# Two neighbouring keys to a partition: another layout for the pages of a latent cache

## The chip, the cores and the metric

The kernel runs on one core of one Trainium2 chip. Its metric is the device time of one launch in microseconds. A launch takes about 5.27 ms, and every engine of the core has work in it: TensorE (PE; its weight loads are PEld), VectorE (DVE), ScalarE (ACT), GpSimd (POOL), SyncE (SP, which here only issues transfers), and the core's 16 DMA engines.

## The reference, cut to what matters

One inference step of a decoder layer for a prompt group of 1024 tokens and a sample group of 8 sequences with 4 new tokens each. The change lies in the sample group's latent attention. Each sequence has 64 pages of 128 cached rows; a row is one key, 256 numbers of latent and 32 of rotated position, 288 numbers of 4 bytes. A page table says which page of the pool comes where.

```python
def one(args):
    qs, rn, pt = args
    past = cache[pt].reshape(-1, MLA_DIM)            # 8192 rows of 288
    keys = jnp.concatenate([past, rn], axis=0)
    s = jnp.einsum('thc,kc->htk', qs, keys).astype(jnp.float32) * MLA_SCALE
    allowed = jnp.arange(P + T)[None, :] <= P + jnp.arange(T)[:, None]
    s = jnp.where(allowed, s, NEG_INF)
    p = jax.nn.softmax(s, axis=-1)
    return jnp.einsum('htk,kc->thc', p.astype(keys.dtype), keys[:, :KV_LORA])
```

All old keys are allowed, and the softmax and the sum run over all of them, so the order in which the old keys stand does not matter.

The largest part of the step is another one: a retrieval of 128 experts for each token. For every token 128 rows of `peer_u` and 128 rows of `peer_v` (1024 numbers, 4096 bytes each) are fetched from the chip's main memory by index.

## The kernel before, in words

The first 1353 us project, turn and attend for the prompt, stage by stage. From then on `peer_experts` runs. From 1811 us POOL gathers rows of `peer_u` into the tiles `peer_ub` (L2415) and rows of `peer_v` into `peer_vb` (L2434), 128 rows of 4096 bytes to a gather, one row to a partition. DVE multiplies each `peer_ub` tile with the token's row (L2533), PE sums each `peer_vb` tile into `peer_acc` (L2655). A turn is four gathers of each kind. `peer_ub` has a ring of two turns: POOL may issue the gathers of turn n when DVE has dotted turn n-2. The ring of `peer_vb` works in the same way with PE.

Other work is woven into these turns: the second part of the prompt's layer first, then `sample_latent_streams` (the function that is changed), then `sample_window_streams`, then the sample group's own end. Each gives an engine a stream of steps with a due time in turns, and the streams of an engine are merged by due time when the program is built. The engines run that order as it stands.

`sample_latent_streams` works in 64 chunks, 32 for sequences 0 to 3 and 32 for sequences 4 to 7. A chunk takes two pages (PG = 2) of each of four sequences (RB = 4), so it loads eight pages into one of four buffers `kv`; in the trace these lie in the tile `peer_arena`. `load_pages` reads a page number from the table and issues one transfer for each page (L1177). SP issues the pages of sequences 0 and 1 of the chunk, ACT those of 2 and 3, page g = 0 first, then page g = 1, and both wait first for the same event: PE has used the buffer four chunks ago (`attended`). The transfers are issued 2.4 chunk periods before the chunk is due.

Of a chunk that has landed, DVE copies the rotary parts together (`krot`), PE turns the keys block by block, 128 keys to a block (`turn`, L1234 and L1237), DVE and ACT copy the turned keys from PE's two banks (L1422 and L1349), PE makes the scores of the chunk (L1249, L1252), ACT the exponents, PE turns these and sums the values (`weigh`, L1270), and DVE adds up. In `turn` and in `weigh` a block is `kv[u][:, bb, g, ...]`: all 128 partitions at one g.

Of the kernel before, what the change touches and what calls it, by code (L numbers as in the profile page):

```python
# [15 lines left out]
ds = bass.ds  # L16

P = 128
# [1100 lines left out]
def sample_latent_streams(nc, a, r, table, sb, banks, sems, start, per, before):  # L1119
# [4 lines left out]

    PG, RB = 2, 4
    W = PG * P
    NC = N_PAGES // PG
    ROUNDS = DB // RB
    CHUNKS = ROUNDS * NC
    QR = H_MLA * DT  # L1130
# [8 lines left out]
    kv = [sb(f"kv{u}", [P, RB, PG, ROW]) for u in range(KB)]  # L1139
    krot = sb("krot", [P, PG, RB, ROPE])  # L1140
    kT_all, kp = sb("kT", [P, RB, 2, W]), sb("kp", [P, W])
    kT = [kT_all[:, bb, :, :] for bb in range(RB)]
# [4 lines left out]
    lc, l = sb("lc", [P, 1]), sb("l", [P, 1])  # L1147
    p, pT = sb("p", [P, W]), sb("pT", [P, PG, P])
    lat, latT = sb("lat", [P, KV_LORA]), sb("latT", [P, 2, H_MLA, RB * DT])
# [6 lines left out]
    kv_loaded = sems(" ".join(f"kv_loaded{u}" for u in range(KB)), 0)  # L1156
    turned, copied = (s.turned0, s.turned1), (s.copied0, s.copied1)
    N_LOADED = 16 * (9 + DB)

    ST = NC + 1  # L1160
    begin = lambda q: start + per * q + (q // NC) * 2 * per

# [5 lines left out]
    def load_pages(eng, q, seqs):  # L1168
        rd, n, u = q // NC, q % NC, q % KB
        pages = [(bb, g, eng.value_load(table[0:1, (rd * RB + bb) * N_PAGES + n * PG + g:(rd * RB + bb) * N_PAGES + n * PG + g + 1],  # L1170
                                        min_val=0, max_val=POOL_PAGES - 1)) for bb in seqs for g in range(PG)]
        if q >= KB:
            eng.wait_ge(s.attended, (q - KB) // NC * ST + (q - KB) % NC + 1)
        elif q == KB - 1:
            eng.wait_ge(s.w_turned, 4)
        for bb, g, page in pages:
            eng.dma_start(kv[u][:, bb, g, :], a.cache_mla[ds(page, 1), :, :].squeeze(0)).then_inc(kv_loaded[u], 16)  # L1177

    def sync(sp):
        yield start - 6 * per  # L1180
        for sem, value in before:
            sp.wait_ge(sem, value)
        for dst, src in (
            (table[:, :], a.page_table),
            (w, a.w_kv_up.rearrange("(k p) (h c) -> p k h c", p=P, h=H_MLA)),
            *[(wuv[:, k, :, :], a.w_kv_up[k * P:(k + 1) * P, :].rearrange("p (h c) -> p h c", h=H_MLA)[:, :, NOPE:]) for k in range(2)],
            (qn[:, :, :], a.qT[0:NOPE, :, SEQ:SEQ + NS]),
            (qp[:, :, :], a.qT[NOPE:QK, :, SEQ:SEQ + NS]),
            *[(rn[rd], a.rows[SEQ + rd * RB * DT:SEQ + (rd + 1) * RB * DT, 0:KV_LORA].rearrange("(b t) c -> t b c", t=DT))
              for rd in range(ROUNDS)],  # L1190
            (mnew[:, :], a.mask_new),
        ):
            sp.dma_start(dst, src).then_inc(s.loaded, 16)
        with nc.allow_non_contiguous_dma("the new tokens' rotary keys, turned: 32 x 32 numbers"):
            for b in range(DB):
                at = b % RB * ROPE
                sp.dma_start(kpn[b // RB][at:at + ROPE, :], a.rows[SEQ + b * DT:SEQ + (b + 1) * DT, KV_LORA:ROW].rearrange("t c -> c t")
                             ).then_inc(s.loaded, 16)
        yield start - 3 * per
        sp.wait_ge(s.loaded, N_LOADED)  # L1200
        for q in range(CHUNKS):
            for bb in range(RB // 2):
                yield begin(q) - 2.4 * per + 0.2 * bb * per
                load_pages(sp, q, [bb])

    def tensor(pe):
# [33 lines left out]
        def scores(q):  # L1240
            rd = q // NC
            done = (q + 1) * UNITS
            pe.wait_ge(copied[0], (done + 1) // 2)
            pe.wait_ge(copied[1], done // 2)
            if q == 0:
                pe.wait_ge(s.q_ready, 2 + DB)
            if q:
                pe.wait_ge(s.probs_ready, rd * ST + q % NC)
            pe.matmul(psc[:, 0:W], qrot[rd][:, :, :, :].rearrange("p b h t -> p (b h t)"), kp[:, :], start=True, stop=False)  # L1249
            for k in range(2):  # L1250
                for bb in range(RB):
                    mm = pe.matmul(psc[bb * QR:(bb + 1) * QR, 0:W], qlat[:, k, rd * RB + bb, :, :].rearrange("p h t -> p (h t)"),  # L1252
                                   kT[bb][:, k, :], start=False, stop=(k == 1))
            mm.then_inc(s.scores_ready, 1)
# [80 lines left out]
    def scalar(act):  # L1335
        def copies():
            for q in range(CHUNKS):
                for i in range(UNITS):
# [9 lines left out]
                    dst = kp[:, :] if i == 0 else kT[(i - 1) // 2][:, (i - 1) % 2, :]  # L1348
                    act.copy(dst, bank[b][:, 0:W]).then_inc(copied[b], 1)  # L1349

        def exponents():
            for rd in range(ROUNDS):
                for n in range(ST):
# [9 lines left out]
                    if n < NC:  # L1363
                        act.activation(p, psc[:, 0:W], ACT.Exp, bias=nb[1 - n % 2][:, :], scale=MLA_SCALE,
                                       accum_out=lc[:, :]).then_inc(s.probs_ready, 1)
# [12 lines left out]
        def pages():  # L1378
            yield start - 3 * per
            act.wait_ge(s.loaded, N_LOADED)  # L1380
            for q in range(CHUNKS):
                for bb in range(RB // 2, RB):
                    yield begin(q) - 2.4 * per + 0.2 * (bb - RB // 2) * per
                    load_pages(act, q, [bb])
# [889 lines left out]
def peer_experts(nc, a, r):  # L2274
# [14 lines left out]
    with ctx:  # L2289
# [36 lines left out]
        half, half_h, half_xn, half_scores = prompt_tail_streams(nc, a, r, carved(arena), (*banks[0], *banks[1:]), prefixed("half_"),  # L2326
                                                                 (-100 * UNIT, -41 * UNIT, -31 * UNIT, 3 * UNIT), UNIT)
        latent, latent_done = sample_latent_streams(nc, a, r, table, carved(arena), banks, prefixed("smla_"), 76 * UNIT, 1.2 * UNIT, half_scores[NTP // 2])
        window, window_done = sample_window_streams(nc, a, r, carved(arena), banks, prefixed("swin_"), 160 * UNIT, 0.6 * UNIT, latent_done)
        tail, tail_s = sample_tail_streams(nc, a, r, carved(arena), banks, prefixed("tail_"), 203 * UNIT, 0.15 * UNIT, window_done)  # L2330
# [579 lines left out]
```

## Time and profile before

| what | us |
|---|---|
| three runs of the kernel | 5268.97, 5270.25, 5271.53 |
| their median | 5270.25 |
| the profiled execution's own time | 5276.93 |
| its span, first to last instruction | 5275.3 |

The profiled execution is 6.7 us (0.13%) above the median of the other runs, and 1.6 us of it lie around the span. Mean granted clock of TensorE over the span: 0.779 of full speed.

How to read it: the profile names stretches of the span in microseconds from its start. DMA share is the mean busy share of the 16 DMA engines as their packets' times add up; since packets overlap a little, it can pass 1. Queue q0 carries what POOL issues (the gathers), q1 what SP issues, q10 what ACT issues. A packet is one contiguous piece; each transfer adds 16 packets of 4 bytes that count its end. The latent attention's pages are issued from 2591 to 3696 us.

### The profile page before, as it was taken

The page shows a single profiled execution, that of the slowest core. Times are in us where ns is not written, and L with a number is a line of the kernel's source. Part 1 is how long each engine was busy: PE and PEld are TensorE (multiplying, and loading weights), DVE is VectorE, ACT ScalarE, POOL GpSimd, SP SyncE. Part 2 cuts the span into 40 slices and gives each one's busy share as a digit, 9 for nine tenths or more (in the row PEclk, how much of TensorE's full clock was granted, in tenths as well). Part 3 has the DMA queues.
Part 4 walks back from the last instruction along what each step waited for, and adds up shares of the span by engine and source line. Part 5 has one row for each costly group of instructions (what it writes and reads, how often), then busy time and mean ns, then how long its engine had stood idle before and what let it go on. Part 6 is the DMA issues. An engine that isn't in the chain of part 4 may idle for free.

```text
span 5275.3 us, 51934 instructions
## 1 busy us (share of the span) xinstructions
PE 3295.0 (62%) x16372; PEld 1574.0 (30%) x16372; DVE 2496.8 (47%) x5985; ACT 582.4 (11%) x1547; POOL 2106.5 (40%) x2221
## 2 busy tenths in 40 slices
PE   6699646797798798667366665666432363433335
PEld 3355335575345443223122222222100141100000
DVE  2011334545111587554566666565675653556520
ACT  1000122322001001000011211211100010000000
POOL 0000100100000145665655555555565554677766
PEclk8899877998898899888578787777655656655667
DMA  5912533202424599999999999999899999999999
GB/s 195 315 58 73 194 115 111 69 24 57 128 68 160 196 338 335 405 410 387 380 386 367 382 377 365 378 377 375 314 411 377 408 410 417 407 401 409 398 372 365
DMA packets 666319, 1544.92 MB, mean 293 GB/s; under 512 B 71737, under 2 KB 351769, under 8 KB 663690
## 3 DMA queue, kind: packets, MB, share of 16 engines
q0 software_dynamic: 305664, 1110.68, 53.9%
q1 hardware_dynamic: 305466, 329.21, 18.9%
q10 hardware_dynamic: 54960, 102.27, 5.7%
q8 instruction: 109, 1.79, 0.1%
q14 instruction: 120, 0.98, 0.1%
HBM read 1472.92 MB, written 117.67 MB: 302 GB/s over the span
## 4 chain that ended last, share of the span: by engine, by line
PE 20%; DMA 18%; DVE 16%; POOL 10%; issue 6%; SPq 3%; ACT 1%; ACTq 0%; DVEq 0%; POOLq 0%
DVE peer_ub L2533 11%; DMA peer_ub<-in_peer_u,peer_eid 10%; PE peer_acc L2655 6%; POOL peer_ub L2415 5%; POOL peer_vb L2434 4%; PE peer_bank L2105 3%; DMA peer_vb<-in_peer_v,peer_eidT 3%; PE peer_bank L2159 3%; PE peer_bank L1237 2%; PE peer_bank L2133 2%; SPq L1545 1%; DMA peer_arena<-in_w_peer_q 1%; PE peer_ptu L1270 1%; DMA peer_arena<-in_cache_dil 1%; DMA peer_arena<-in_w_out 1%
## 5 line engine op out<-in xcount | busy, mean ns | idle before, releaser
L2415 POOL DMA_INDIRECT peer_ub<-in_peer_u,peer_eid x1024 | 993.1, 970 | 1406.4 <-DVE peer_act_in L2533 665.2
L2533 DVE CUSTOM_DVE_ANT_0 peer_ub<-peer_ub,peer_xp 128x1024 f32<-128x1024 f32 x1056 | 1225.7, 1217 | 628.7 <-DMA peer_ub<-in_peer_u,peer_eid 586.4
L2655 PE MATMUL peer_acc<-peer_vb,peer_Z 128*32 128x512 f32 x4000 | 782.3, 924 | 915.6 <-DMA peer_vb<-in_peer_v,peer_eidT 911.1
L2434 POOL DMA_INDIRECT peer_vb<-in_peer_v,peer_eidT x1000 | 969.3, 969 | 429.7 <-issue 278.2
L2655 PEld LDWEIGHTS peer_acc<-peer_vb,peer_Z 128*32 128x32 f32 x4000 | 141.8, 147 | 1390.1 <-DMA peer_vb<-in_peer_v,peer_eidT 1032.8
L268 PE MATMUL proj_acc<-w_in,xT 128*128 128x436 f32 x1152 | 426.7, 533 | 45.0 <-DMA w_in<-in_w_in 41.7
L2105 PE MATMUL peer_bank<-peer_arena 128*128 128x512 f32 x768 | 353.2, 614 | 76.5 <-issue 29.5
L1237 PE MATMUL peer_bank<-ident,peer_arena 128*128 128x128 f32 x1024 | 215.4, 318 | 213.2 <-DVE peer_arena L1422 164.2
L268 PEld LDWEIGHTS proj_acc<-w_in,xT 128*128 128x128 f32 x1152 | 220.2, 192 | 251.3 <-issue 246.2
L488 POOL TENSOR_TENSOR lat_ytmp<-lat_y,lat_ytab 128x192 f32<-128x192 f32 x36 | 21.3, 592 | 642.5 <-DMA lat_ytab<-in_rope_dil 640.4
L2159 PE MATMUL peer_bank<-peer_arena 128*128 128x128 f32 (+2 forms) x768 | 245.8, 476 | 17.9 <-DMA peer_arena<-in_w_peer_q 17.9
L287 DVE COPY proj_o<-proj_acc 128x436 f32<-128x436 f32 x72 | 44.1, 612 | 428.5 <-PE proj_acc L268 428.5
L1349 ACT COPY peer_arena<-peer_bank 128x256 f32<-128x256 f32 x384 | 134.4, 374 | 904.1 <-PE peer_bank L1234 505.4
L2105 PEld LDWEIGHTS peer_bank<-peer_arena 128*128 128x128 f32 x768 | 150.6, 198 | 271.7 <-issue 271.6
L1237 PEld LDWEIGHTS peer_bank<-ident,peer_arena 128*128 128x128 f32 x1024 | 123.4, 156 | 340.5 <-DVE peer_arena L1422 174.4
L1422 DVE COPY peer_arena<-peer_bank 128x256 f32<-128x256 f32 x192 | 81.2, 423 | 290.2 <-PE peer_bank L1237 289.9
L2159 PEld LDWEIGHTS peer_bank<-peer_arena 128*128 128x128 f32 x768 | 132.1, 202 | 124.8 <-issue 73.2
L2438 POOL MEMSET peer_Z<- 128x4096 f32 x1 | 3.5, 3512 | 329.6 <-POOLq L2816 329.6
L2133 PE MATMUL peer_bank<-peer_arena 128*128 128x512 f32 x256 | 118.6, 621 | 21.0 <-DMA peer_arena<-in_w_out 21.0
L1249 PE MATMUL peer_psc<-peer_arena 128*128 128x256 f32 x128 | 56.6, 532 | 94.7 <-DVE peer_arena L1422 48.5
L2558 DVE TENSOR_TENSOR peer_h<-peer_acc,peer_h 128x512 f32<-128x512 f32 x18 | 11.6, 685 | 194.6 <-PE peer_acc L2655 194.6
L1252 PE MATMUL peer_psc<-peer_arena 128*32 128x256 f32 x1024 | 87.5, 470 | 0.0
(407 smaller groups left out, 3970.2 us busy)
## 6 DMA issues: line engine op xcount, KB each, us to landing
peer_arena<-in_w_in SPq DMA_DIRECT2D x72, 512.0 KB, 5.2
peer_arena<-in_cache_mla ACTq DMA_DIRECT2D x256, 144.0 KB
peer_arena<-in_cache_mla SPq DMA_DIRECT2D x256, 144.0 KB
peer_arena<-in_w_peer_q SPq DMA_DIRECT2D x64, 512.0 KB, 6.3
out<-in_cache_dil ACTq DMA_DIRECT2D x8, 4088.0 KB, 87.7
peer_arena<-in_cache_dil SPq DMA_DIRECT2D x144, 128.0 KB, 16.6
peer_ub<-in_peer_u,peer_eid POOLq DMA_INDIRECT x1024
peer_vb<-in_peer_v,peer_eidT POOLq DMA_INDIRECT x1000
```

The lines of the kernel that those rows point to most:

```text
L268: mm = pe.matmul(acc[n % 2][:, 0:chunk], xT[:, k, t * P:(t + 1) * P], wt[u][:, k, :], start=(k == 0), stop=(k == KD - 1))
L1237: mm = pe.transpose(bank[b][:, at], kv[q % KB][:, bb, g, k * P:(k + 1) * P], r.ident)
L1252: mm = pe.matmul(psc[bb * QR:(bb + 1) * QR, 0:W], qlat[:, k, rd * RB + bb, :, :].rearrange("p h t -> p (h t)"), kT[bb][:, k, :], start=Fal ...
L1349: act.copy(dst, bank[b][:, 0:W]).then_inc(copied[b], 1)
L1422: dve.tensor_copy(kT[(i - 1) // 2][:, (i - 1) % 2, :], bank[b][:, 0:W]).then_inc(copied[b], 1)
L2105: mm = pe.matmul(pg[M % 2][:, :], wg[M % RW][:, k, :], xT[:, k, :], start=(k == 0), stop=(k == KD - 1))
L2133: mm = pe.matmul(pg[c][:, :], mT[:, k, t * P:(t + 1) * P], wo_out[:, c, k, :], start=(k == 0), stop=(k == KD - 1))
L2159: mm = pe.matmul(pg[i % 2][:, 0:(t1 - t0) * P], wq[i % 3][:, k, :], x2T[:, k, t0 * P:t1 * P], start=(k == 0), stop=(k == KD - 1))
L2415: pool.indirect_dma_start(ub[n % RING_U][e][:, :], None, a.peer_u, bass.IndirectOffsetOnAxis(ap=at, axis=0)).then_inc(u_loaded[n % RING_U] ...
L2434: pool.indirect_dma_start(rows[e][:, :], None, a.peer_v, bass.IndirectOffsetOnAxis(ap=eidT[t % 2][:, token:token + 1], axis=0)).then_inc(l ...
L2533: ins = dve.tensor_tensor_reduce(out=ub[n % RING_U][e][:, :], in0=ub[n % RING_U][e][:, :], in1=xp[:, :], scale=1.0, scalar=0.0, op0=ALU.mu ...
L2655: mm = pe.matmul(acc[c][e * NS:(e + 1) * NS, :], Z[:, e, j, :], rows[e][:, c * 512:(c + 1) * 512], start=(j == 0), stop=(j == V_TURNS(t) - 1))
```

## The change

A page had its 128 keys on the 128 partitions, 288 numbers each, and the chunk's two pages of a sequence stood side by side at g = 0 and g = 1. Now a page lies on 64 partitions, page g = 0 on partitions 0 to 63 and page g = 1 on 64 to 127, and each partition takes two neighbouring keys of the page, 576 numbers that are contiguous in the cache and in the buffer. The index that was the page's (g) is now the key's place in its pair (j), so that a block of 128 keys is made of the even keys of two pages, or of the odd ones. Nothing else is edited: the steps that read the buffer take the same slices.

```diff
     PG, RB = 2, 4
     W = PG * P
+
+    HALF = P // PG
     NC = N_PAGES // PG
     ROUNDS = DB // RB
     CHUNKS = ROUNDS * NC
...
         for bb, g, page in pages:
-            eng.dma_start(kv[u][:, bb, g, :], a.cache_mla[ds(page, 1), :, :].squeeze(0)).then_inc(kv_loaded[u], 16)
+            eng.dma_start(kv[u][g * HALF:(g + 1) * HALF, bb, :, :], a.cache_mla[ds(page, 1), :, :].squeeze(0).rearrange("(p j) c -> p j c", j=PG)).then_inc(kv_loaded[u], 16)
```

No engine's row changes its place. On SP, where a chunk's pages are issued in the latent attention, the rows of before are these (`in_cache_mla` is the cache, `peer_table` the page table, and the two numbers are partitions and elements on each):

```order
L1177 DMA peer_arena<-in_cache_mla 128x288
L1177 ISA
L1177 DMA peer_arena<-in_cache_mla 128x288
L1170 TENSOR_LOAD peer_table
L1170 ISA x2
```

And of the change, at the same place of the same engine:

```order
L1179 DMA peer_arena<-in_cache_mla 64x576
L1179 ISA
L1179 DMA peer_arena<-in_cache_mla 64x576
L1172 TENSOR_LOAD peer_table
L1172 ISA x2
```

Nothing moved: the 256 page transfers of SP and the 256 of ACT have another shape, and line numbers after the new line are higher by two.

## Rows read from the trace of the kernel before

**Rows 1.** Windows by stage: us, busy and count by engine, PEclk, DMA share, GB/s.
```profile
2591.00:3700.00 1109.00, 682.25 (x4645) 283.12 (x4646) 659.78 (x1685) 203.09 (x634) 615.07 (x639) 0.77 1.00 377
3700.00:4700.00 1000.00, 409.28 (x3054) 157.69 (x3053) 565.77 (x1243) 54.61 (x117) 587.78 (x601) 0.62 1.00 393
```

**Rows 2.** DMA queues, 2591 to 3700 us (packets, MB, share), and the pages' issues.
```profile
q0 software_dynamic: 92419, 336.54, 79.0%
q1 hardware_dynamic: 37742, 42.73, 11.0%
q10 hardware_dynamic: 36569, 37.47, 10.0%
...
peer_arena<-in_cache_mla ACTq DMA_DIRECT2D x256, 144.0 KB
peer_arena<-in_cache_mla SPq DMA_DIRECT2D x256, 144.0 KB
```

**Rows 3.** Waits, 2591 to 3700 us: total us, times, longest us.
```profile
DVE peer_arena L1422 <- PE peer_bank L1237: 278.9, 111, 6.5
POOL peer_ub L2415 <- DVE peer_act_in L2533: 271.5, 77, 9.2
...
PE peer_acc L2655 <- DMA peer_vb<-in_peer_v,peer_eidT: 19.4, 3, 10.0
DVE peer_ub L2533 <- DMA peer_ub<-in_peer_u,peer_eid: 17.6, 3, 10.3
```

**Rows 4.** A window of 60 us inside the stage, columns as in rows 1.
```profile
2820.00:2880.00 60.00, 38.20 (x248) 15.19 (x244) 35.08 (x68) 9.74 (x32) 32.65 (x33) 0.76 0.94 339
```

**Rows 5.** DMA queue q1 in 2340 to 2400 us, then in 4380 to 4440 us.
```profile
q1 hardware_dynamic: 6750, 3.39, 18.7%
...
q1 hardware_dynamic: 2592, 9.44, 38.5%
```

**Rows 6.** Issues of L2370 (32 partitions of 1024 numbers) and L2356 (32 of 2048).
```profile
L2370 SPq DMA_DIRECT2D peer_x<-xn_scratch x4: 302/414/426, 4670.0 to 4671.2; - x4
...
L2356 SPq DMA_DIRECT2D peer_S<-scores_scratch x1: 302/302/302, 4621.4 to 4621.4; - x1
```

**Rows 7.** Windows around the loads of L2370, columns as in rows 1.
```profile
4660.00:4672.00 12.00, 4.26 (x18) 0.88 (x18) 8.06 (x28) 3.76 (x6) 8.98 (x10) 0.50 1.03 410
4672.00:4674.00 2.00, 0.02 (x3) 0.05 (x4) 2.00 (x3) 0.32 (x1) 1.33 (x2) 0.50 1.06 401
4674.00:4676.00 2.00, 2.00 (x12) 0.63 (x16) 2.00 (x5) 0.00 (x0) 0.00 (x0) 0.50 1.01 260
4676.00:4678.00 2.00, 1.62 (x8) 0.00 (x0) 0.72 (x3) 1.23 (x2) 0.93 (x1) 0.50 1.04 264
4678.00:4680.00 2.00, 0.00 (x0) 0.00 (x0) 0.00 (x0) 0.25 (x1) 1.29 (x2) 0.50 1.02 377
```

**Rows 8.** Windows around the load of L2356, columns as in rows 1.
```profile
4624.00:4626.00 2.00, 0.32 (x4) 0.00 (x0) 0.00 (x0) 0.00 (x0) 1.42 (x2) 0.83 1.19 346
4626.00:4628.00 2.00, 0.00 (x0) 0.00 (x0) 0.57 (x1) 0.00 (x0) 1.39 (x2) 1.00 0.88 236
4628.00:4638.00 10.00, 3.64 (x16) 0.59 (x16) 4.08 (x8) 0.00 (x0) 7.56 (x9) 0.50 1.02 408
```

**Rows 9.** DMA queues, 4674 to 4678 us: packets, MB, share of 16 engines.
```profile
q0 software_dynamic: 177, 0.64, 63.7%
q1 hardware_dynamic: 159, 0.40, 38.2%
```

**Rows 10.** Timeline of SP and ACT: four of the pages' issues, start us, us.
```profile
2689.81 0.85 SPq L1177 DMA_DIRECT2D peer_arena<-in_cache_mla  x2
...
2689.80 0.90 ACTq L1177 DMA_DIRECT2D peer_arena<-in_cache_mla  x2
...
2706.72 0.85 SPq L1177 DMA_DIRECT2D peer_arena<-in_cache_mla  x2
...
2712.42 0.84 ACTq L1177 DMA_DIRECT2D peer_arena<-in_cache_mla  x2
```

## The prediction, as it was put on record

> **What bounds the kernel now.** I looked first at the windows by stage, then at the queues, then at the waits of the stage that the change touches.
>
> While the pages are loaded, 2591 to 3700 us, the DMA engines' packets add up to the whole stretch: share 1.00, 377 GB/s [rows 1]. No other engine comes near: PE is busy 682 us of the 1109, DVE 660. But a share of 1.00 is not full. Where the gathers alone keep every DMA engine busy, the share is 1.03 and the rate 410 GB/s (the first window of [rows 7]). So of the 1109 us about 1109 x (1 - 1.00/1.03) = 32 us are left. Part of that lies in places such as 2820 to 2880 us, where the share sinks to 0.94 [rows 4]; I count it as 30.
>
> The waits say the same. Nobody waits much for a gather in this stage: DVE 17.6 us in three waits, PE 19.4 us in three [rows 3]. DVE waits for PE's turned keys (278.9 us) and POOL for DVE to free a `peer_ub` tile (271.5 us). No wait for a page is among them. The reader should see two limits that lie close together: an order of steps in which PE and DVE wait for each other, and, some 3% behind it, the DMA engines. Take DMA time away, and little happens. Add more than about 30 us of it, and the DMA engines become what ends last. Gathers then come late, DVE dots and PE sums late, the rings are freed late, and POOL issues the next gathers late.
>
> After 3700 us the share is again 1.00 at 393 GB/s [rows 1], so time lost in the stage isn't won back later.
>
> **The change, part by part.** The engines' instructions stay as they are, in number, order and shape; even the waits count the same, since every page still adds 16 to the buffer's semaphore. Blocks of 128 keys are read as before, so PE, DVE, ACT and POOL get neither more nor less work: nothing. Only the 512 page transfers change, 256 of SP and 256 of ACT, 144 KB each [rows 2]: 512 x 147,456 bytes = 75.5 MB, in two ways.
>
> *Longer pieces.* A page becomes 64 pieces of 2304 bytes instead of 128 of 1152. The price of a piece comes from two stretches of q1. In 2340 to 2400 us, 6750 packets with 3.39 MB take 18.7% of 16 engines for 60 us: 26.6 ns at 502 bytes. In 4380 to 4440 us, 2592 packets with 9.44 MB take 38.5%: 142.6 ns at 3642 bytes [rows 5]. The line through both is 8 ns + 0.037 ns per byte. In the stage itself q10 has 36,569 packets with 37.47 MB in 10.0% of the 1109 us, 48.5 ns at 1025 bytes [rows 2], where the line gives 46. So halving the pieces takes away 512 x 64 = 32,768 times 8 ns, over 16 engines 16 us of DMA time. Bounds: 0, since DMA isn't waited for, to 16.
>
> *Half the partitions.* All eight pages of a chunk used to spread over 128 partitions each. Now a page goes to one half of them. The trace of before has no load of 64 partitions, but it has loads of 32, in stretches where nothing but gathers runs beside them: four loads of 128 KB by L2370 and one of 256 KB by L2356 [rows 6]. In the first case the rate goes from 410 to 401, 260, 264 and 377 GB/s in four windows of 2 us [rows 7], while the share stays at 1.01 to 1.06: the engines stay busy, but each packet takes longer. What didn't move is (9 + 150 + 146 + 33) x 2 = 676 KB, for 524 KB loaded: 1.29 bytes lost for each byte. In the second the rate is 346, 236 and 408 against 410: (64 + 174) x 2 + 2 x 10 = 496 KB for 262 KB, or 1.9, with a share that falls to 0.88, so something else than the load may be in it [rows 8].
>
> Why so much? Suppose that writes enter the memory by 16 equal ways of 410/16 = 25.6 GB/s, and the 32 partitions have n of them. From 4674 to 4678 us q1 moved 0.40 MB and q0 0.64 MB [rows 9], 100 and 160 GB/s. The gathers, on all partitions, put 10 GB/s on each way, the load 100/n more; so n is at least 100/15.6 = 6.4. With eight of sixteen, each is at 22.5 of 25.6, which is nearly full, and the other eight idle. In that picture each byte of the load costs the time of one further byte: the full ways set the pace, and the others wait. The estimate from it is 1.0 byte lost per byte, the measured rows say 1.29.
>
> Does a load of 64 partitions have the same eight ways, or all sixteen? No row shows it. If all, the price is nothing; if the same eight, every page pays. I take eight: the only rows with fewer than 128 partitions are these, both pay, and half of the ways goes with half of the memory more readily than a quarter does. Transfers to the two halves would still balance if they ran at the same time. But SP and ACT both issue page 0 and then page 1, and both are released by the same event: at 2689.8 us they start within 0.01 us of each other, though at 2706.7 and 2712.4 they do not [rows 10]. A queue that runs alone is one-sided too. I put 0.85 of the bytes as one-sided.
>
> The sum: 75.5 MB at 410 GB/s is 184 us. At 1.0 lost per byte and 0.85 it is 157 us of DMA time, at 1.29 it is 202; I take 170, since a chunk's pages change sides midway and are shorter than the 524 KB of the rows. Less 16 for the pieces, less 30 that the stage has left over: **+124 us**. Onto the profiled execution's own 5276.9 us that is 5401; the median of the runs shown is 6.7 us lower, so I forecast **5394 us**. The stage from 2591 us would last about 1233 us instead of 1109, at 418/1233 = 339 GB/s.
>
> The Trainium skill speaks against this change outright. Its page "SBUF — State Buffer", section "Door 1: The DMA port swizzle (why `[64,N]` ≈ `[32,N]`)", says that the partitions are reached by 16 ports, four neighbouring partitions to each, that the same eight ports come round again after 32 partitions, and that only partitions from 64 up have the other eight. By that rule 64 partitions are no better off than 32, and the trace's 32-partition rows fit its eight. It gives 196 GB/s for a lone load of 64 partitions and 328 for 128, both at 1 MiB; an estimate by these is 75.5/0.196 - 75.5/0.328 = 155 us of DMA time for the pages, where I took 170.
>
> **The rivals.**
>
> *All ways are open to 64 partitions.* Then only the saving is left, 16 us of DMA time. If the stage passed all of it on, the time would be 5254 us; if, as the waits have it, nobody waits for DMA there, 5270. For it: the rows show only 32 partitions. Against it: the count of eight ways above. It decides as soon as 64 partitions have some 13 of 16 ways (156 us x (16/13 - 1) = 36), for then the loss falls below what is saved and left over.
>
> *The stage swallows it.* The extra stays under 16 + 30 us, because what can't be written at once waits in some buffer while the other half's turn comes. This needs less than 0.3 bytes lost per one-sided byte: 5270 us. Against it: the loads in rows 7 and 8 found no such room for 262 KB, and a chunk's pages of one half are 295 KB or more where SP and ACT run together.
>
> *It costs more than the sum.* Once gathers are late, the order of steps is no longer ahead of them: PE holds a V sum that waits for its gather and with it the key turns queued behind, DVE a dot and the key copies behind it. Then the 30 us left over aren't used up, and 1.29 is the price for all bytes: 184 x 1.29 - 16 = +221, 5491 us. For it: the 1.29 and 1.9 of the rows. Against it: the rings hold two turns.
>
> *The pieces aren't merged.* A page could still go as 128 pieces of 1152 bytes, now on 64 partitions: the saving falls out, +140, 5410 us. Against it: SP's rows show 64x576.
>
> **How the numbers follow.** The forecast, the sum above with its terms between the bounds, 0.70, which with unmerged pieces (0.02) gives 5300 to 5470. It costs more: 0.13, up to 5491. All ways open: 0.09, of which I put 0.05 as faster and 0.04 within the limit of what can be told. Swallowed: 0.06, within it. The range leaves out the cases at 5270 and below (0.15) and what lies beyond the dearer case: 5305 to 5490. The low end is half of the measured loss, 0.5 x 184 x 0.85 = 78, less 46, which is +32. A measurement of this kernel tells changes over 0.2%, about 10 us, from none: faster 0.05, same 0.10, slower 0.85.
>
> **What would show it.** Right: q1 and q10 have some 16,400 packets fewer each, with the same bytes; the stage moves about 340 GB/s at a share not lower than now; the mean time of a q0 packet goes up; and DVE's and PE's waits for gathers, 17.6 and 19.4 us now, grow to a hundred or more, together about as much as the stage gets longer. Stages before 2591 and after the last page keep their lengths. Wrong: the stage keeps about 1109 us and 377 GB/s with fewer packets, so 64 partitions have all ways; or the share drops while DVE and PE wait for pages, so the landing of pages and not the rate is what counts. The prediction fails in size if the halves of SP and ACT drift apart and balance.

## The result, and the profile after

The change makes the kernel slower: 5402.7 us, the median of four runs (5392.2 to 5405.8), against 5270.9 (5269.0 to 5274.8), ratio 1.0239 with a 95% interval from 1.0224 to 1.0255. The forecast was 5394. The profiled execution is the fastest of its four, 5392.2 us with a span of 5389.8; its pages begin at 2576.8 us, 14 us earlier than in the profile of before, although nothing is changed ahead of them. Such starts lie between 2577 and 2592 us in the seven profiles that are compared here, so stages are compared here by their own length.

The issues of the pages (source view) and the windows by stage, columns as in [rows 1], of the changed kernel:

```profile
L1179 ACTq DMA_DIRECT2D peer_arena<-in_cache_mla x256: 476/491/1353, 2576.8 to 3806.0; - x128
L1179 SPq DMA_DIRECT2D peer_arena<-in_cache_mla x256: 468/469/1328, 2576.9 to 3805.7; - x128
```

```profile
2577.00:3806.00 1229.00, 701.49 (x4639) 283.82 (x4639) 658.02 (x1680) 203.10 (x634) 613.36 (x637) 0.74 1.03 338
3806.00:5389.00 1583.00, 637.43 (x4178) 193.10 (x4178) 795.43 (x1740) 65.96 (x136) 988.80 (x1016) 0.62 1.00 390
```

The stage of the pages lasts 1229 us, where it lasted 1105 (2591 to 3696): +124. Behind it stand 1583 us, 4 more than before. The DMA share is 1.03 instead of 1.00, so the few per cent that the DMA engines had left are used up, and yet they move 338 GB/s where they moved 377 [rows 1]. Busy engines that move less: each packet takes longer.

The DMA queues of that stretch (packets, MB, share of 16 engines):

```profile
q0 software_dynamic: 91947, 334.80, 77.8%
q1 hardware_dynamic: 21312, 42.42, 12.9%
q10 hardware_dynamic: 20160, 37.18, 12.4%
```

q10 has 16,409 packets fewer than in [rows 2] with nearly the same bytes; its share times the stretch is 152 us, where it was 111. One of its packets takes 0.124 x 1229 us x 16 / 20,160 = 121 ns at 1844 bytes, where the line of the prediction, 8 ns + 0.037 ns per byte, gives 76. The gathers pay too: q0's share is 956 us for 334.8 MB, 2.86 us per MB, against 876 us for 336.5 MB, 2.60, before.

The sum of all queues' shares gives the DMA time of a stage more finely than the windows do. Before it was 100.3% of 1109 us, 1112, of which 1108 stand before 3696 us (q8 and q14, instruction queues, are 0.3% of it, here and in the stages below). Now it is 103.4% of 1229 us, 1271. That is **+163 us of DMA time, of which +124 show in the stage**.

The waits of the stage (total us, times, longest us):

```profile
POOL peer_ub L2417 <- DVE peer_act_in L2535: 331.6, 77, 12.9
DVE peer_arena L1424 <- PE peer_bank L1239: 323.6, 111, 9.0
...
PE peer_acc L2657 <- DMA peer_vb<-in_peer_v,peer_eidT: 78.3, 28, 11.5
DVE peer_ub L2535 <- DMA peer_ub<-in_peer_u,peer_eid: 70.5, 25, 21.6
```

PE and DVE now wait for gathers in 53 places for 149 us together; in [rows 3] it was 37 us in six. What waits behind them grows with it: POOL for a free `peer_ub` tile from 271.5 to 331.6 us, DVE for PE's turned keys from 278.9 to 323.6. No wait for a page is among the waits, before or now.

### The profile page after: what moved, and what is told of

Its sections match the earlier page's. It is cut to its first block, busy times and chain, and to the rows that moved or that the text cites. A ratio compares the mean times of both kernels' runs of the same rounds, so it can differ in the third digit from the quotient of the medians.

```text
span 5389.8 us, 51934 instructions
## 1 busy us (share of the span) xinstructions
PE 3307.4 (61%) x16372; PEld 1568.0 (29%) x16372; DVE 2496.1 (46%) x5985; ACT 581.7 (11%) x1547; POOL 2110.0 (39%) x2221
## 4 chain that ended last, share of the span: by engine, by line
DMA 28%; PE 16%; POOL 11%; DVE 11%; issue 6%; SPq 3%; ACT 0%; ACTq 0%; DVEq 0%; POOLq 0%
DMA peer_ub<-in_peer_u,peer_eid 13%; DMA peer_vb<-in_peer_v,peer_eidT 11%; DVE peer_ub L2535 8%; POOL peer_ub L2417 6%; POOL peer_vb L2436 4%; PE peer_acc L2657 4%; PE peer_bank L2107 3%; PE peer_bank L2161 2%; PE peer_bank L2135 2%; SPq L1547 1%; DMA peer_arena<-in_w_peer_q 1%; DMA peer_arena<-in_cache_dil 1%; DMA peer_arena<-in_w_out 1%; PE peer_bank L1239 1%; PE peer_ptu L2110 1%
## 5 line engine op out<-in xcount | busy, mean ns | idle before, releaser
L2657 PE MATMUL peer_acc<-peer_vb,peer_Z 128*32 128x512 f32 x4000 | 800.3, 944 | 992.1 <-DMA peer_vb<-in_peer_v,peer_eidT 987.4
L2107 PEld LDWEIGHTS peer_bank<-peer_arena 128*128 128x128 f32 x768 | 149.4, 196 | 271.5 <-issue 271.5
```

The lines of the kernel that those rows point to most:

```text
L2107: mm = pe.matmul(pg[M % 2][:, :], wg[M % RW][:, k, :], xT[:, k, :], start=(k == 0), stop=(k == KD - 1))
L2657: mm = pe.matmul(acc[c][e * NS:(e + 1) * NS, :], Z[:, e, j, :], rows[e][:, c * 512:(c + 1) * 512], start=(j == 0), stop=(j == V_TURNS(t) - 1))
```

## The experiments

Two theories were to be told apart. One: a page on half of the partitions reaches half of the ways into the memory, and loses against the gathers. The rival: pieces of 2304 bytes take more of the DMA engines' turns from the gathers, wherever they land.

**ACT begins with the upper half.**

```diff
-        for bb, g, page in pages:
+        for bb, g, page in (pages if seqs[0] < RB // 2 else pages[::-1]):
```

> The changed kernel, but ACT issues its two pages of a sequence in the other order, upper half first, while SP still begins with the lower half. Pieces, bytes and instructions stay. Halves theory: where SP and ACT issue together (77 of 128 pairs within 0.3 us in the trace of before) each half gets one stream, so about 60% of the one-sided loss goes: DMA time of about 170 x 0.4 = 70 us instead of 170, less 16 and 30, about +25 us over the kernel before: 5280 to 5320 us, and the stage moves 360 to 375 GB/s. Rival, that the longer pieces themselves take the queue's turns from the gathers: nothing changes, 5395 to 5410 us and 338 GB/s.

Measured: 5357.3 us, ratio 1.0155 (1.0134 to 1.0176). This misses both expectations. The rival falls as the whole cause, for pieces and bytes are the same and 45 us are back. But the recovery was to be most of the loss, and it is a third. Fewer pairs start together than the expectation took from the kernel before (57 of 128 within 0.3 us in this run's trace, not 77), though the first pages of 55 of the 64 chunks still do. The queues of its stage, 1187 us long:

```profile
q0 software_dynamic: 91869, 334.52, 78.7%
q1 hardware_dynamic: 21312, 42.42, 12.6%
q10 hardware_dynamic: 20160, 37.18, 11.6%
```

With 0.3% of the instruction queues these are 103.2%, 1225 us of DMA time: +117 instead of +163. So two streams to opposite halves cancel in small part only. That suggests that the theory had the wrong partner: a page would lose not mainly against the other queue's page but against the gathers. This run alone does not show it; the half dose below tests it.

**Even and odd partitions instead of halves.**

```diff
-            eng.dma_start(kv[u][g * HALF:(g + 1) * HALF, bb, :, :], a.cache_mla[ds(page, 1), :, :].squeeze(0).rearrange("(p j) c -> p j c", j=PG)).then_inc(kv_loaded[u], 16)
+            eng.dma_start(kv[u][g:P:PG, bb, :, :], a.cache_mla[ds(page, 1), :, :].squeeze(0).rearrange("(p j) c -> p j c", j=PG)).then_inc(kv_loaded[u], 16)
```

> The changed kernel, but page 0 of a sequence lies on the even partitions and page 1 on the odd ones: again 64 partitions and 64 pieces of 2304 bytes to a page, now spread over the whole memory. Halves theory: no side is left out over a transfer, and only neighbouring pieces may still meet; near the kernel before, 5250 to 5300 us, q1 and q10 packets near 93 to 110 ns instead of 140 to 148. Rival, longer pieces or fewer partitions as such: like the changed kernel, 5395 to 5410 us.

Measured: 5276.3 us, ratio 1.0006 (0.9995 to 1.0017): no change against the kernel before. The windows and queues of its stage:

```profile
2588.00:3701.00 1113.00, 691.22 (x4639) 285.31 (x4639) 656.51 (x1680) 203.32 (x634) 613.09 (x636) 0.76 0.99 374
```

```profile
q0 software_dynamic: 92273, 335.99, 78.9%
q1 hardware_dynamic: 21315, 42.43, 10.2%
q10 hardware_dynamic: 20160, 37.18, 9.2%
```

The same 64 partitions, the same 64 pieces of 2304 bytes, and a q10 packet takes 0.092 x 1113 x 16 / 20,160 = 81 ns instead of 121. (The expectation counted the pieces of 2304 bytes alone, without the packets of 4 bytes: in the trace these take 98 ns on q1 and 99 on q10, where the changed kernel has 140 and 148. They lie inside the expected 93 to 110.) So neither the pieces nor the number of partitions cost anything; which partitions they are does. The sum of shares is 98.6%, 1097 us, 11 us of DMA time less than before, and nothing of it reaches the end. This run is the first rival of the prediction made real, a page with all ways open, and it lands where that rival's no-gain branch put it: a saving of DMA time is worth nothing while DMA is not what is waited for.

**Halves with short pieces.**

```diff
-            eng.dma_start(kv[u][g * HALF:(g + 1) * HALF, bb, :, :], a.cache_mla[ds(page, 1), :, :].squeeze(0).rearrange("(p j) c -> p j c", j=PG)).then_inc(kv_loaded[u], 16)
+            eng.dma_start(kv[u][g * HALF:(g + 1) * HALF, bb, :, :], a.cache_mla[ds(page, 1), :, :].squeeze(0).rearrange("(j p) c -> p j c", j=PG)).then_inc(kv_loaded[u], 16)
```

> Pages on the two halves as in the change, but each partition takes keys p and p + 64 of the page, so a page is again 128 pieces of 1152 bytes. Halves theory: the loss stays and the saving of 16 us of DMA time falls out: 5400 to 5430 us. Rival, longer pieces: as the kernel before, 5265 to 5280 us.

Measured: 5410.3 us, ratio 1.0258 (1.0237 to 1.0280). The loss stands with pieces as short as before, so the rival is out from this side as well. The queues of its stage, 1234 us:

```profile
q0 software_dynamic: 91675, 333.82, 79.5%
q1 hardware_dynamic: 37440, 42.42, 12.5%
q10 hardware_dynamic: 36288, 37.18, 11.9%
```

104.2% of 1234 us are 1286 us: +178 us of DMA time, without any saving from longer pieces. This is the loss by itself. At 410 GB/s the shares add up to 1.03 [rows 7], so 178 us of shares are 173 us at that rate, 173 x 0.410 = 71 MB not moved, for 75.5 MB of pages: **0.94 bytes lost for each byte loaded**. Against the changed kernel (+163) it makes the longer pieces worth 15 us of DMA time, with shares rounded to 0.1% of 1234 us, so to about 1 us for each queue.

**Half the dose, then a quarter.** The new layout for the sequences that SP loads alone (`bb < RB // 2`), then for the first of four alone (`bb == 0`); the others as before.

```diff
-            eng.dma_start(kv[u][g * HALF:(g + 1) * HALF, bb, :, :], a.cache_mla[ds(page, 1), :, :].squeeze(0).rearrange("(p j) c -> p j c", j=PG)).then_inc(kv_loaded[u], 16)
+            dst, src = (kv[u][g * HALF:(g + 1) * HALF, bb, :, :], a.cache_mla[ds(page, 1), :, :].squeeze(0).rearrange("(p j) c -> p j c", j=PG)) if bb < RB // 2 else (
+                kv[u][:, bb, g, :], a.cache_mla[ds(page, 1), :, :].squeeze(0))
+            eng.dma_start(dst, src).then_inc(kv_loaded[u], 16)
```

> SP's pages (sequences 0 and 1 of a chunk) in the new layout, ACT's in that of before: half the dose. Halves theory with some 30 us that the stage has left over: 85 - 8 - 30 = +47 us, 5310 to 5325 us. Without anything left over the loss would be half of the measured 132 us, +66 us, 5335 to 5345 us. If only SP's and ACT's pages meeting each other mattered, not pages and gathers, the loss would nearly vanish: 5270 to 5290 us.

> The changed layout for one sequence in four of a chunk (the first), the old one for the other three: a quarter of the dose. By the four runs before, the loss is about 178 us of DMA time for all pages, and the stage has swallowed 34 to 48 us of it each time: 44 - 4 = 40 us of DMA time, all of it swallowed, so 5266 to 5285 us, no change that can be told. If the stage has nothing left over and the loss goes with the pages: a quarter of 132 us, +33 us, 5300 to 5310 us.

Measured: half, 5318.4 us, ratio 1.0082 (1.0058 to 1.0106); a quarter, 5276.4 us, ratio 1.0003 (0.9992 to 1.0013). Both came as expected. The half's DMA time is 103.6% of 1140 us (q0 79.6%, q1 12.5%, q10 11.2%), 1181: +73, and its stage is 36 us longer. With ACT in the old layout no page on the other half is there to meet SP's, and half of the loss remains: pages on one half lose against what goes to all partitions, which here is the gathers and ACT's pages. The quarter's queues, over its stage of 1107 us:

```profile
q0 software_dynamic: 91956, 334.85, 79.8%
q1 hardware_dynamic: 29376, 42.42, 12.1%
q10 hardware_dynamic: 36288, 37.18, 10.9%
```

103.1%, 1141 us: +33 us of DMA time, where a quarter of 163 is 41, and the stage is 2 us longer. Nearly all of it is swallowed. In the table a stage goes from the first page's issue to the last; the last column has the median of the kernel before that was timed along with the run.

| pages on halves | DMA time | stage | swallowed | time | kernel before |
|---|---|---|---|---|---|
| none (before) | | 1105 | | 5270.9 | |
| a quarter | +33 | +2 | 31 | 5276.4 | 5274.6 |
| half (SP's) | +73 | +36 | 37 | 5318.4 | 5272.1 |
| all, ACT upper first | +117 | +82 | 35 | 5357.3 | 5272.1 |
| all (the change) | +163 | +124 | 39 | 5402.7 | 5270.9 |
| all, short pieces | +178 | +130 | 48 | 5410.3 | 5272.1 |

**The disputed cost by itself.** Pages loaded behind the kernel's last store, with no other transfer beside them.

> The kernel before, with loads added behind its last store, when no other transfer runs: five groups of 16 pages (2.36 MB each), each group waited for before the next: on 128 partitions; all on partitions 0 to 63, two keys each; all on the even 64 partitions, two keys each; in turn on 0 to 63 and on 64 to 127, two keys each; all on partitions 0 to 31, four keys each. It computes what the kernel before computes, and its time is longer by the added loads. Eight of sixteen ways to each half: about 400 GB/s (6 us), 200 (12 us), near 400, between 200 and 400, 200. If half of the partitions is no limit to a lone transfer: all five near 400. If the ways go with the count of partitions: 400, 200, 200, 200 to 400, 100.

This first form was inconclusive. SP needs 0.6 us here to issue a page of 64 partitions, so no group of that shape could pass 147 KB / 0.6 us = 246 GB/s; in windows inside the five groups the rates are 278, 214, 230, 230 and 207 GB/s, the third and fourth with the DMA engines at shares of 0.78 and 0.75 only. The second form takes four pages to a transfer:

```diff
                     sp.wait_ge(own.stored, 16 * (LAST + 4))
+                    n = 0
+                    for parts, keys in ((lambda m: slice(0, P), 4), (lambda m: slice(0, 64), 8), (lambda m: slice(64, P), 8),
+                                        (lambda m: slice(0, P, 2), 8), (lambda m: slice(m % 2 * 64, m % 2 * 64 + 64), 8),
+                                        (lambda m: slice(0, 32), 16)):
+                        for m in range(8 if keys < 16 else 4):
+                            dst = arena[parts(m), m * keys * ROW:(m + 1) * keys * ROW]
+                            sp.dma_start(dst, a.cache_mla[4 * m:4 * m + 4].rearrange("g (p j) c -> (g p) (j c)", j=keys)).then_inc(own.probed, 16)
+                            n += 16
+                        sp.wait_ge(own.probed, n)
```

> The kernel before with loads added behind its last store, as in the first probe, but four pages to a transfer (590 KB), so that issuing, about 0.6 us each, is no limit. Eight transfers, 4.7 MB, in each group and every group waited for: on 128 partitions; on partitions 0 to 63; on 64 to 127; on the even ones; in turn on the lower and the upper half; and four transfers, 2.4 MB, on 0 to 31. It computes what the kernel before computes. Eight of sixteen ways to each half: about 400 GB/s, 200, 200, 350 to 400, 200 to 300, 200. If half of the partitions is no limit: all near 400. If the ways go with the count of partitions, the last is at 100.

Windows from the middle of the six groups, in their order (the last number is GB/s):

```profile
5266.00:5276.00 10.00, 0.00 (x0) 0.00 (x0) 0.00 (x0) 0.00 (x0) 0.00 (x0) 0.50 1.01 413
5280.00:5300.00 20.00, 0.00 (x0) 0.00 (x0) 0.00 (x0) 0.00 (x0) 0.00 (x0) 0.50 1.03 210
5305.00:5325.00 20.00, 0.00 (x0) 0.00 (x0) 0.00 (x0) 0.00 (x0) 0.00 (x0) 0.50 1.01 207
5330.00:5340.00 10.00, 0.00 (x0) 0.00 (x0) 0.00 (x0) 0.00 (x0) 0.00 (x0) 0.50 0.99 406
5345.00:5363.00 18.00, 0.00 (x0) 0.00 (x0) 0.00 (x0) 0.00 (x0) 0.00 (x0) 0.50 1.01 220
5368.00:5377.00 9.00, 0.00 (x0) 0.00 (x0) 0.00 (x0) 0.00 (x0) 0.00 (x0) 0.50 1.02 207
```

All partitions 413, lower half 210, upper half 207, even ones 406, the two halves in turn 220, and 32 partitions 207. The DMA engines are fully busy in all six: the share can't tell a load at half rate from one at full rate. The lower or the upper 64 partitions take half of the rate, no more than 32 do, while every second partition takes nearly all of it. On one queue, transfers that go to the two halves in turn gain 5% over one half.

The Trainium skill's page "SBUF — State Buffer", section "Can I just issue two DMAs to hit both halves?", says that two concurrent transfers, one to a tile at partition 0 and one to a tile at partition 64, serialize and were measured at only 6% over a single one. The 220 against 210 GB/s here agree with it.

## Why the prediction was right, step by step

*What bounds the stage.* Right. The prediction counted 30 us that the DMA engines had left before they would be what ends last; the five rows of the table, from a quarter of the dose to all of it, swallow 31 to 48. Of these rows the quarter is the test: in the others the engines are full, at shares of 1.03 to 1.04, and what the shares add up to beyond the stage's length then has to come out near 40. The even and odd layout shows the same from the other side: 11 us less, nothing gained.

*Engines' instructions unchanged.* Right for the work that counts as busy (the stage's DVE 658.0 us, ACT 203.1, POOL 613.4, against 659.8, 203.1 and 615.1 over a stretch 4 us longer), but it missed one thing: issuing a page now keeps SP 469 ns instead of 333 and ACT 491 instead of 356 in the median (before: the kernel's own source view). The even and odd layout issues as slowly, at no measurable cost.

*Longer pieces.* Right: 16 us of DMA time were expected, the runs show 15 (short against long pieces on halves) and 11 (even and odd against the kernel before). The medians on halves are 8 us apart (5410.3 against 5402.7), but the intervals of the two ratios overlap, so what it is worth in time is not shown.

*Eight ways for each half.* Right as a rate, and now measured: 210 and 207 GB/s against 413, as eight of sixteen equal ways would give; the ways themselves no run here counts. The choice of eight from rows with 32 partitions was the step with the most doubt. One thing in those rows was overlooked: by the kernel's source the four loads of L2370 go to the four quarters of the partitions, two to each half, within 1.3 us on one queue. They still lost 1.29 bytes per byte, so the trace of before already had a sign that halves on one queue do not balance.

*The size of the loss.* 170 us of DMA time at 410 GB/s were put down, 173 measured. That it is so close is in part luck, for it has two factors, and the runs speak against both. The loss for a byte was taken as 1.1, between the picture's 1.0 and the 1.29 of the rows, and 0.85 of the bytes as one-sided, together 0.92; the runs show 0.94. SP's pages alone, which have no other stream to balance with, cost 73 + 8 = 81 us of shares (the 8 being half of what longer pieces save), or about 0.85 bytes lost for each byte: 1.1 was too dear. The 0.85 rested on the thought that SP's and ACT's pages on opposite halves would balance; with ACT's order turned around, 117 + 15 = 132 of the 178 us stayed. The two errors made up for each other.

*Where it shows.* The rate was to be 339 GB/s and is 338, the stage was to grow from 1109 us to 1233 and grew from 1105 to 1229, by 124 us both times. Behind the last page nothing is won back (1583 us against 1579), and the medians are 132 us apart, 8 more than was put down. PE's and DVE's waits for gathers were to grow to a hundred or more, together about as much as the stage; they are 78 and 71, so less than said for each, and together they grew by 112.

Of the rivals, all ways open is what the even and odd layout has. Swallowed is what happens to a quarter of the dose, but not for that rival's reason: the loss is there, +33 us of DMA time, and goes into the time that the engines had left. The dearer case, in which nothing is left over and every byte costs 1.29, did not come. Unmerged pieces did not come either: q10 has 16,409 packets fewer. The run with short pieces is that rival made real, and its 5410.3 us are the rival's 5410.

What stays open is why opposite halves win back the quarter of the loss that they do. It would take, for each packet, the DMA engine and the way that it took, which the profile does not have.

## What to carry to other kernels

Ask of every transfer not only how many partitions and how long its pieces are, but which partitions: the lower or the upper 64 cost the DMA engines what 128 would for twice the bytes, while every second one of 128 costs nothing extra (other sets of 64 were not tried). Busy DMA engines are not a rate; read the GB/s beside the share. And before counting a saving or a cost in DMA time, look who waits for DMA in that stage: here 11 us saved and the first 30 us or so added meant nothing, and beyond them nearly every microsecond counted.

## What the runs showed of the hardware that was not expected

How long an issue keeps its engine goes with the shape: 333 ns on SP for 128 x 288, 469 for 64 x 576 and 599 for 64 x 2 x 288 (short pieces on halves), always 144 KB. It does not go with the bytes: in the two probes SP's issues, most of them to 64 partitions, took 596 ns in the median for 147 KB and for 590 KB. Why a page on 64 partitions takes 596 ns there and 469 in the stage is open. And transfers on two queues to opposite halves, 132 of 178 us of the loss kept, help far less than one transfer that spans both.
